# One inference step of a four-part decoder trunk on one core: float32 weight products in five matmuls per weight tile instead of six

## The chip, the cores and the metric

The program runs on one core of a Trainium2 chip. The metric is the device time of one execution in microseconds (us); lower is better. Three executions of the kernel before took 1680.46, 1684.72 and 1685.53 us, so the time before is 1684.72 us (median). A separate execution was profiled.

## The reference, cut to what matters

The reference is one step of a decoder with width 1024 for two groups of tokens that share the weights: one new sequence of 512 tokens, and 8 sequences with 8 new tokens each (64). All 576 tokens go through the same weight products.

```python
# layer 0
proj = rmsnorm(h) @ w_in                       # 1024 -> 4096: q, forget, value, gate
h = h + hgrn2_recurrence(...) * silu(g) @ w_o  # 8 heads of 128
h = h + conv_ffn(rmsnorm(h))                   # 1024 -> 2*2816 -> 1024
# shared keys and values, per-head log-forget
k, v, fl = split(rmsnorm(h) @ w_kvf)           # 1024 + 1024 + 16 columns
# layer 1
q, gate = split(rmsnorm(h) @ w_qg)             # 1024 + 1024
h = h + (softmax(q k' + c_q - c_k) v * sigmoid(gate)) @ w_o   # 16 heads of 64
h = h + conv_ffn(rmsnorm(h))

def conv_ffn(h):
    u, gate = split(h @ w_in)
    a = conv_b + sum(ext(u)[:, j:j+T] * conv_w[j] for j in range(3))
    return (silu(a) * gate) @ w_out
```

The 8 small sequences attend to 512 cached keys and values each, in pages of 128 that a table of page numbers names, and to their own new keys.

## The kernel before, in words

Activations lie transposed in SBUF: features on the 128 partitions, the 576 tokens (T) along the free axis, in 8 tiles of features (DT). All is float32, and the weight products are made from two float32r operands each, a high part and a rest: w_hi and w_lo of the weights, xh and xl of the activations.

**Weights.** A block of weights is 128 output features by up to 8 tiles of 128 input features. There are 217 blocks in one fixed order: B_MIX (32, four for each recurrence head), B_WO0 (8), B_FI0 (44, value u and gate in turn), B_FO0 (24, three for each output tile, with 8, 8 and 6 weight tiles), B_KV (17: one block whose 16 real columns are the log-forget logits, then key and value in turn), B_QG (16: query and gate in turn), B_WO1 (8), B_FI1 (44), B_FO1 (24). SyncE loads them into four buffers. ScalarE makes w_hi (hi, L436) and VectorE makes w_lo (lo, L793), with two buffers each; a split may start once the block two places earlier is used up (block_done).

**Products** (gemm, L1482 to L1503). TensorE accumulates a tile of 128 by 576 in one of two pairs of PSUM banks (acc), 288 tokens (HALF) in each bank. For each weight tile it runs w_hi with xl, w_lo with xh and w_hi with xh, each for both halves, so six matmuls of 288 columns (L1499). A tile may start when the one two places earlier has been read out (evac).

**Read-out.** VectorE empties a tile in one instruction of 576 columns, or three in the first FFN product:

```python
nc.vector.tensor_tensor(halves(dst), acc[:, tp, :, 0:HALF], halves(rms[:]), ALU.mult).then_inc(done, 1)   # scaled, L806
nc.vector.tensor_tensor(halves(tile_of(h, m)), halves(tile_of(h, m)), acc[:, tp, :, 0:HALF], ALU.add)     # add_h, L1031
```

**A pair of the first FFN product** (pair, 22 in each layer, DVE from L1046 on). Block b is u, block b+1 the gate. VectorE scales u (L1056, L1057, L1059), ScalarE starts the convolution (L593) and then splits w_hi for block b+2 (L436), VectorE makes its w_lo (L793) and adds the two other taps (L1070, L1072, twice), ScalarE takes the silu (L597) and splits w_hi for block b+3, GpSimd multiplies the silu with rms (L1399) while VectorE makes w_lo for b+3, VectorE multiplies with the gate (L1080), ScalarE rounds the product to gh (L600), and VectorE subtracts it to get glo (L1084). VectorE does these in this order and only then takes the next pair.

**The recurrence** (mixer) is pipelined over heads: the four products of head t, the decayed products of head t-1 (many small matmuls, grow and take on VectorE) and the output of head t-2, woven by hand. The four tiles of a head are scaled as gr, fr, qr and vT.

**Keys, queries, attention.** In the key and value part each pair has two products, the transposes of the values and a mean over head pairs (L1682). In the attention (att, 8 steps of two heads, and one sample sequence in each) SyncE loads 2 MB of key pages into Kd, a bias row NC, a bias B and 2 MB of value pages into Vd for each sample; VectorE takes row maxima (L1205) and scales (L1218), ScalarE takes the exponentials (L708), TensorE transposes (L1748) and multiplies. The key pages of sample 0 are fetched before the last blocks of B_QG are used up. The first 288 tokens of the first two tiles of B_WO1 are multiplied while the last sample is still in work.

Of the kernel before, what the change touches and what calls it, by code (L numbers as in the profile page):

```python
# [34 lines left out]
HALF = T // 2  # L35
DT = 8
# [14 lines left out]
B_MIX, B_WO0, B_FI0, B_FO0, B_KV, B_QG, B_WO1, B_FI1, B_FO1 = 0, 32, 40, 84, 108, 125, 141, 149, 193  # L51
T_MIX, T_WO0, T_FI0, T_FO0, T_KV, T_QG, T_WO1, T_FI1, T_FO1 = 0, 32, 40, 84, 92, 109, 125, 133, 177
N_BLOCKS = 217


C_ID, C_MEAN, C_HEAD, C_PAIR, C_REP, C_HALF, C_BLK, C_KEEP, C_KEEPC, C_OWN = 0, 128, 256, 384, 512, 640, 642, 650, 1226, 1802
N_CONST = 1804
# [30 lines left out]
def build(nc, d):  # L88
    ctx = ExitStack()
    with ctx:  # L90
# [9 lines left out]
        xh = sb("xh", [P, DT, T], F32R)  # L100
        xl = sb("xl", [P, DT, T], F32R)
# [9 lines left out]
        eps = sb("eps", [P, 1])  # L111
        base = (nc.sbuf_base + 63) // 64 * 64
# [18 lines left out]
        oh = mx("oh", [P, DT, T], F32R)  # L131
        ol = mx("ol", [P, DT, T], F32R)
# [22 lines left out]
        gh = ff("gh", [P, FT, T], F32R)  # L155
        glo = ff("glo", [P, FT, T], F32R)
# [8 lines left out]
        x2h = kv("x2h", [P, DT, T], F32R)  # L165
        x2l = kv("x2l", [P, DT, T], F32R)
        k_at = kv.at
        KT = kv("KT", [P, DT, T])
        Vt = kv("Vt", [P, NCH, 8 * P])
        Vst = kv("Vst", [P, 8 * P])  # L170
        q_at = kv.at
        QT = kv("QT", [P, DT, T])
# [6 lines left out]
        gate_log = kv("gate_log", [P, T])  # L179
# [5 lines left out]
        rep16 = t1("rep16", [FOX, P])  # L185
        assert t1.at <= q_at + DT * T * 4
        t2 = Region("kvu", q_at + DT * T * 4)
        vT2 = t2("vT2", [P, 2, T])
        t3 = Region("dec", x_at)
        Kd = t3("Kd", [P, PAGES, 8 * P])  # L190
# [3 lines left out]
        Og = t3("Og", [P, P]); B = t3("B", [P, T]); NC0 = t3("NC0", [P, 2, P])  # L194
# [4 lines left out]
        Pr = t4("Pr", [P, 2, 2, SEQ])  # L199
        PT = t4("PT", [P, 2, 2, NCH, P])  # L200
        Vd = t4("Vd", [P, PAGES, 8 * P]); Pd = t4("Pd", [P, T])
        assert t4.at <= base + 2 * DT * T * 4, t4.at - base
        ah = Region("ao", k_at)("ah", [P, DT, T], F32R)
        al = Region("ao", q_at)("al", [P, DT, T], F32R)
# [5 lines left out]


# [6 lines left out]
        def unit_bank(i, s):  # L218

            return (units.index((i, s)) + 1) % 2  # L220
# [13 lines left out]
        def tile_no(s, a):  # L234
# [6 lines left out]
        hi_done, lo_done, block_done, evac = sem("hi_done"), sem("lo_done"), sem("block_done"), sem("evac")  # L241
# [19 lines left out]
            "ld_kv", "pg_in", "cl_in", "fx_ok", "fb_ok", "fe_t", "flf_ok", "c16_ok", "f_out", "c_scan", "rep_ps", "c_ok", "c_dram")]  # L261
        gq_ok, kr_ok, ksq_ok, km_ps, kln_ok, krk_ok, kn_ok, v2_ok, v2_ps, vt_ok = [sem(n) for n in (
# [35 lines left out]
        def _(sp):  # L298
# [52 lines left out]
            for dst, src in ((pair_mean[:], d["consts"][:, C_PAIR:C_PAIR + P]),  # L351
                             (half_col[:], d["consts"][:, C_HALF:C_HALF + 2]),
                             (own_col[:], d["consts"][:, C_OWN:C_OWN + 2]), (keep_c[:], d["consts"][:, C_KEEPC:C_KEEPC + T]),
                             (rep16[:], d["consts"][0:FOX, C_REP:C_REP + P])):
                sp.dma_start(dst, src).then_inc(ld_kv, 16)
# [14 lines left out]
            load(Pos(B_KV + 16), d["w_kv"][16])  # L370
# [61 lines left out]
        def _(act):  # L432
# [141 lines left out]
            def ffn(layer, b_in, b_out, g_next, n_norm, h_base, s_base):  # L574

                n_h0 = h_base
                for m in range(DT):
                    if m:
                        hi(Pos(b_in - 8 + m + 1))
                    out_tile(m, n_h0 + m + 1, None, s_base + m, G_FFN + 8 * layer)  # L580
                hi(Pos(b_in + 1))
                stats(n_norm)
                nc.scalar.preload_act_table_set("silu_and_others")
                def pair(k, i):
# [15 lines left out]
                    nc.scalar.activation(tile_of(gh, f), sil[:], ACT.Copy).then_inc(gh_ok, 1)  # L600
# [26 lines left out]
            def key_norm(src, p, n, split=None):  # L627
# [3 lines left out]
                if split is not None:  # L631
                    hi(split)
                act.wait_ge(km_ps, n + 1)
# [13 lines left out]
            hi(Pos(B_KV + 2))  # L647
            act.wait_ge(fb_ok, 1)
            nc.scalar.activation(fe[:], fx[:], ACT.Abs).then_inc(fe_t, 1)
            act.wait_ge(fe_t, 1)  # L650
            nc.scalar.activation(fe[:], fe[:], ACT.Exp, scale=-1.0).then_inc(fe_t, 1)
            act.wait_ge(fe_t, 2)
            nc.scalar.activation(fe[:], fe[:], ACT.Ln, bias=1.0).then_inc(fe_t, 1)

            def kv_pair(k, p, i, step, first):
                if not first:
                    hi(Pos(B_KV + 2 + 2 * k, i, step))
                    value_out(p - 1, p - 1)
                gain_hi(x2h, p, G_MIX + DT)
                hi(Pos(B_KV + 3 + 2 * k, i, step))  # L660
# [21 lines left out]
            def qg_pair(k, p, i, step, last=False):  # L682
# [4 lines left out]
                key_norm(QT, p, p + 8, None if last else Pos(B_QG + 3 + 2 * k, i, step))  # L687
# [5 lines left out]
            with act.Fori(1, 3) as i:  # L693
                qg_pair(0, 2 * i, i, 4)
                qg_pair(1, 2 * i + 1, i, 4)
            qg_pair(0, 6, 3, 4)
            qg_pair(1, 7, 3, 4, True)


            def att(i):  # L700
                cur, prev = i < NSEQ, i > 0

                def ex(s, a):

                    x, w, n, at = tile_no(s, a), P * (NCH - s), 3 * i + min(s, 2), tile_at(s)
                    act.wait_ge(mx_ok, 8 * i + (x + 1 if s < 2 else 6 + 2 * a))
                    wait(act, t_ps, 2 * n - 2)
                    nc.scalar.activation(Pr[:, n % 2, a, at:at + w], acc[:, unit_bank(i, min(s, 2)), a, at:at + w], ACT.Exp,  # L708
                                         scale=-1.0, bias=nm[:, x:x + 1], accum_out=rs[:, x:x + 1]).then_inc(ex_ok, 1)
# [1262 lines left out]
```

## Time and profile before

| what | value |
|---|---|
| median of three executions | 1684.72 us |
| the profiled execution: device time | 1679.2 us |
| the profiled execution: span on the core | 1677.6 us |
| mean granted TensorE clock, share of 2.4 GHz | 0.982 |
| TensorE matmul busy (PE) | 1626.1 us, 97% |
| TensorE weight load busy (PEld) | 1551.8 us, 92% |
| VectorE busy (DVE) | 853.1 us, 51% |
| ScalarE busy (ACT) | 617.2 us, 37% |
| GpSimd busy (POOL) | 289.2 us, 17% |

PE is matmul on TensorE, PEld its weight loads (they overlap PE), DVE is VectorE, ACT is ScalarE, POOL is GpSimd, SP is SyncE, which issues the transfers. L1499 is a line of the kernel. "<-" behind an idle time names what ended it. The chain of waits is followed back from the last instruction, at each step to what released it.

### The profile page before, as it was taken

The numbers are of one execution on the slowest core, as the hardware profiler recorded it, in microseconds if no ns is written. First come the engines' busy times: TensorE is split into PE (matmuls) and PEld (weight loads), VectorE is DVE, ScalarE is ACT, GpSimd is POOL, SyncE is SP. The second block draws the span as 40 slices with busy tenths as digits, with TensorE's granted clock in tenths as the row PEclk, the third lists the DMA queues.
The fourth block names the chain that finished last, engine by engine and source line by source line (L and its number), as shares of the span: only waits on it lengthen the run. The fifth ranks groups of instructions, "written<-read, shape, count | busy, mean of one in ns | idle before, by whom it ended". The sixth has DMA issues, their size and how long they took to land.

```text
span 1677.6 us, 36444 instructions
## 1 busy us (share of the span) xinstructions
PE 1626.1 (97%) x14346; PEld 1551.8 (92%) x14346; DVE 853.1 (51%) x1506; ACT 617.2 (37%) x979; POOL 289.2 (17%) x356
## 2 busy tenths in 40 slices
PE   7999999979999999999999999888999999999997
PEld 7999999869999999999999999655799999999997
DVE  6666776634555555423343444566445555554221
ACT  6344443324333333322233345555343333333110
POOL 1222222212222222100000100122022222221000
PEclk9999999979999999999999999999999999999999
DMA  5222222212222222222333334489422222222330
GB/s 199 77 79 79 79 78 81 77 53 80 88 82 81 79 84 88 76 90 82 94 109 121 125 97 145 141 324 319 160 80 87 77 87 75 88 83 88 104 95 30
DMA packets 52019, 174.34 MB, mean 104 GB/s; under 512 B 6930, under 2 KB 8354, under 8 KB 51922
## 3 DMA queue, kind: packets, MB, share of 16 engines
q1 hardware_dynamic: 46994, 155.83, 28.7%
q0 software_dynamic: 4928, 17.12, 2.9%
q8 instruction: 72, 1.18, 0.3%
q14 instruction: 25, 0.20, 0.0%
HBM read 160.36 MB, written 12.57 MB: 103 GB/s over the span
## 4 chain that ended last, share of the span: by engine, by line
PE 72%; issue 2%; DMA 2%; DVE 1%; ACT 1%; SPq 1%; POOL 0%; DVEq 0%; ACTq 0%; POOLq 0%
PE acc L1499 67%; DMA dec_B<-c_samp 2%; PE aux L1682 1%; PE aux L1748 1%; PE acc L1780 1%; SPq L377 1%; PE aux L1803 1%; PE aux L1761 0%; PE acc L1731 0%; PE aux L1543 0%; ACT att_Pr L708 0%; DVE att_Pr L1218 0%; DVE w_lo L793 0%; PE aux L1594 0%; ACT w_hi L436 0%
## 5 line engine op out<-in xcount | busy, mean ns | idle before, releaser
L1499 PE MATMUL acc<-xl,w_hi 128*128 128x288 f32 x2176 | 483.5, 304 | 8.5 <-DVE w_lo L977 8.5
L1499 PE MATMUL acc<-xh,w_hi 128*128 128x288 f32 x2176 | 468.2, 297 | 0.0
L1499 PE MATMUL acc<-xh,w_lo 128*128 128x288 f32 x2176 | 468.2, 297 | 0.0
L793 DVE TENSOR_TENSOR w_lo<-w_raw,w_hi 128x1024 fp32r<-128x1024 f32 (+1 forms) x216 | 282.4, 1308 | 330.3 <-ACT w_hi L436 328.7
L1499 PEld LDWEIGHTS acc<-xl,w_hi 128*128 128x128 f32 x2176 | 352.5, 190 | 18.1 <-DVE w_lo L977 8.5
L1499 PEld LDWEIGHTS acc<-xh,w_hi 128*128 128x128 f32 x2176 | 352.9, 190 | 0.0
L1499 PEld LDWEIGHTS acc<-xh,w_lo 128*128 128x128 f32 x2176 | 352.6, 190 | 0.0
L436 ACT ACTIVATE w_hi<-w_raw 128x1024 fp32r<-128x1024 f32 (+1 forms) x216 | 223.4, 1034 | 266.7 <-PE acc L1499 234.7
L1499 PE MATMUL acc<-ffn_glo,w_hi 128*128 128x288 f32 x704 | 151.1, 295 | 0.0
L1499 PE MATMUL acc<-ffn_gh,w_lo 128*128 128x288 f32 x704 | 149.8, 293 | 0.0
L1499 PE MATMUL acc<-ffn_gh,w_hi 128*128 128x288 f32 x704 | 148.9, 293 | 0.0
L1499 PEld LDWEIGHTS acc<-ffn_gh,w_lo 128*128 128x128 f32 x704 | 112.8, 188 | 0.0
L1499 PEld LDWEIGHTS acc<-ffn_gh,w_hi 128*128 128x128 f32 x704 | 112.4, 187 | 0.0
L1499 PEld LDWEIGHTS acc<-ffn_glo,w_hi 128*128 128x128 f32 x704 | 111.9, 187 | 0.0
L1399 POOL TENSOR_TENSOR ffn_sil<-ffn_sil,rms 128x576 f32<-128x576 f32 x44 | 63.3, 1439 | 255.1 <-ACT ffn_sil L597 255.1
L593 ACT ACTIVATE ffn_a<-ffn_u,gains 128x512 f32<-128x512 f32 x88 | 50.5, 621 | 110.7 <-DVE ffn_u L1059 110.7
L597 ACT ACTIVATE ffn_sil<-ffn_a 128x576 f32<-128x576 f32 x44 | 30.2, 686 | 142.3 <-DVE ffn_a L1072 142.3
L600 ACT ACTIVATE ffn_gh<-ffn_sil 128x576 f32 (+1 forms) x44 | 30.2, 686 | 107.4 <-DVE ffn_sil L1080 107.4
L1070 DVE SCALAR_TENSOR_TENSOR ffn_a<-ffn_u,gains,ffn_a 128x512 f32<-128x512 f32 x88 | 65.8, 748 | 6.0 <-DVE ffn_a L1072 1.7
L1319 POOL TENSOR_TENSOR ssq<-ssq,sq 128x576 f32<-128x576 f32 x21 | 30.1, 1433 | 223.0 <-ACT sq L621 129.8
L1031 DVE TENSOR_TENSOR h<-h,acc 128x576 f32<-128x576 f32 x32 | 24.1, 754 | 72.6 <-PE acc L1499 72.6
L799 DVE SCALAR_TENSOR_TENSOR xl<-h,gains,xh 128x576 fp32r<-128x576 f32 x32 | 39.1, 1223 | 36.1 <-ACT xh L449 36.1
(252 smaller groups left out, 2128.1 us busy)
## 6 DMA issues: line engine op xcount, KB each, us to landing
w_raw<-w_fi_in SPq DMA_DIRECT2D x88, 512.0 KB, 3.5
w_raw<-w_fo_in SPq DMA_DIRECT2D x32, 512.0 KB, 3.5
dec_Kd<-cache_k_in SPq DMA_DIRECT2D x32, 512.0 KB, 5.5
att_Vd<-cache_v_in SPq DMA_DIRECT2D x32, 512.0 KB, 5.7
w_raw<-w_mix_in SPq DMA_DIRECT2D x31, 512.0 KB, 3.6
w_raw<-w_kv_in SPq DMA_DIRECT2D x17, 512.0 KB, 3.6
w_raw<-w_o_in SPq DMA_DIRECT2D x16, 512.0 KB, 3.6
w_raw<-w_qg_in SPq DMA_DIRECT2D x16, 512.0 KB, 3.5
```

The source lines that it names most:

```text
L377: sp.dma_start(Kd[:, j, :], row_of(d["cache_k"], at[j])).then_inc(kd_in, 16)
L436: nc.scalar.activation(w_hi[:, pos.slot % SPL, 0:width], w_raw[:, pos.slot, 0:width], ACT.Copy)\
L593: nc.scalar.activation(dst, src, ACT.Identity, scale=col_of(gains, cw + 2 * FT + f), bias=col_of(gains, G_CB + FT * layer + f)).then_inc(c ...
L597: nc.scalar.activation(sil[:], a_[:], ACT.Silu).then_inc(sil_ok, 1)
L600: nc.scalar.activation(tile_of(gh, f), sil[:], ACT.Copy).then_inc(gh_ok, 1)
L793: nc.vector.tensor_tensor(w_lo[:, pos.slot % SPL, 0:width], w_raw[:, pos.slot, 0:width], w_hi[:, pos.slot % SPL, 0:width].bitcast(F32), AL ...
L799: nc.vector.scalar_tensor_tensor(out=tile_of(dst, m), in0=tile_of(h, m), scalar=col_of(gains, g + m), in1=tile_of(src_hi, m).bitcast(F32), ...
L1031: nc.vector.tensor_tensor(halves(tile_of(h, m)), halves(tile_of(h, m)), acc[:, tp, :, 0:HALF], ALU.add)\
L1070: nc.vector.scalar_tensor_tensor(out=a_[:, 0:SEQ], in0=u[:, j:j + SEQ], scalar=w, in1=a_[:, 0:SEQ], op0=ALU.mult, op1=ALU.add)
L1319: nc.gpsimd.tensor_tensor(ssq[:], ssq[:], sq[:], ALU.add).then_inc(ssq_done, 1)
L1399: nc.gpsimd.tensor_tensor(sil[:], sil[:], rms[:], ALU.mult).then_inc(silr_ok, 1)
L1499: mm = nc.tensor.matmul(dst[:, hf, 0:HALF], W[:, sp_, 128 * (j0 + j):128 * (j0 + j) + 128], X[:, kt, HALF * hf:HALF * hf + HALF], start=(f ...
```

## The change

Each weight tile takes five matmuls instead of six, of 320, 256, 320, 320 and 512 columns. The tokens are cut at 320 (TA) instead of 288: the first 320 lie in the upper part of the first bank, the other 256 (TB) at the start of the second. The high and the low operand lie in one tensor, so that w_hi runs with both for the last 256 tokens in one matmul of 512 columns; the share of the low operand lands in the upper half of the second bank and must be added at the read-out. Every read-out thus takes more instructions:

```diff
+TA, TB = 320, 256
-                    for n, (W, X) in enumerate(((w_hi, rl), (w_lo, rh), (w_hi, rh))):
-                        for hf in hfs:
-                            mm = nc.tensor.matmul(dst[:, hf, 0:HALF], W[:, sp_, ...], X[:, kt, HALF * hf:HALF * hf + HALF], ...)
+                    if 0 in parts:
+                        nc.tensor.matmul(to_a, lo_w, x[:, 0, t:t + TA], start=begin, stop=False)
+                    if 1 in parts and not begin:
+                        nc.tensor.matmul(to_b, lo_w, x[:, 0, t + TA:t + T], start=False, stop=False)
+                    if 0 in parts:
+                        nc.tensor.matmul(to_a, hi_w, x[:, 1, t:t + TA], start=False, stop=False)
+                        mm = nc.tensor.matmul(to_a, hi_w, x[:, 0, t:t + TA], start=False, stop=end)
+                    if 1 in parts:
+                        mm = nc.tensor.matmul(to_bb, hi_w, x[:, :, t + TA:t + T], start=begin, stop=end)
...
+            def emptied(dst, banks, n, factor, tile, done):
+                nc.vector.tensor_tensor(rest[:, n], banks[:, 1, TB:2 * TB], factor[:, TA:T], ALU.mult)
+                nc.vector.tensor_tensor(dst, tokens_of(banks), factor, ALU.mult).then_inc(added, 1)
+                dve.wait_ge(added, tile + 1)
+                nc.vector.sem_inc(evac, 1)
+                nc.vector.tensor_tensor(dst[:, TA:T], dst[:, TA:T], rest[:, n], ALU.add).then_inc(done, 1)
...
-                nc.vector.tensor_tensor(halves(dst), acc[:, tp, :, 0:HALF], halves(rms[:]), ALU.mult).then_inc(done, 1)
+                emptied(dst, acc[:, tp], tp, rms[:], b - more, done)
...
# add_h
+                nc.vector.tensor_tensor(hm, hm, tokens_of(acc[:, tp]), ALU.add).then_inc(added, 1)
+                dve.wait_ge(added, tile + 1)
+                nc.vector.tensor_tensor(hm[:, TA:T], hm[:, TA:T], acc[:, tp, 1, TB:2 * TB], ALU.add).then_inc(h_ok, 1)
...
# u of a pair of the first FFN product
-                    nc.vector.tensor_tensor(u[:, 2:2 + HALF], acc[:, tp, 0, 0:HALF], rms[:, 0:HALF], ALU.mult)
-                    nc.vector.tensor_tensor(u[:, 2 + HALF:2 + SEQ], acc[:, tp, 1, 0:SEQ - HALF], rms[:, HALF:SEQ], ALU.mult)
+                    nc.vector.tensor_tensor(rest[:, tp], acc[:, tp, 1, TB:2 * TB], rms[:, TA:T], ALU.mult)
+                    nc.vector.tensor_tensor(u[:, 2:2 + SEQ], ut[:, 0:SEQ], rms[:, 0:SEQ], ALU.mult)
+                    nc.vector.tensor_tensor(us[:, :, 2:], by_seq(ut[:, SEQ:T]), by_seq(rms[:, SEQ:T]), ALU.mult).then_inc(added, 1)
+                    dve.wait_ge(added, t_in + 2 * f + 1)
+                    nc.vector.sem_inc(evac, 1)
+                    nc.vector.tensor_tensor(u[:, 2 + TA:2 + SEQ], u[:, 2 + TA:2 + SEQ], rest[:, tp, 0:SEQ - TA], ALU.add)
+                    nc.vector.tensor_tensor(us[:, :, 2:], us[:, :, 2:], by_seq(rest[:, tp, SEQ - TA:TB]), ALU.add).then_inc(u_ok, 1)
...
-                    nc.vector.tensor_tensor(halves(sil[:]), acc[:, 1 - tp, :, 0:HALF], halves(sil[:]), ALU.mult).then_inc(prod_ok, 1)
+                    emptied(a_[:], acc[:, 1 - tp], 1 - tp, sil[:], t_in + 2 * f + 1, prod_ok)
```

Further parts:

```diff
# the block of the log-forget logits goes (B_KV has 16 blocks); instead, grouped and not split
+            def logits():
+                pe.wait_ge(wg_ok, 1)
+                for hf in range(2):
+                    for j in range(2):
+                        for g in range(4):
+                            mm = nc.tensor.matmul(aux[32 * g:32 * g + 32, 2 + hf, 0:HALF], w_log[:, kt, :],
+                                                  h[:, kt, HALF * hf:HALF * hf + HALF], start=(j == 0), stop=(j == 1),
+                                                  tile_position=(0, 32 * g))
+            def group_sums():
+                for hf in range(2):
+                    mm = nc.tensor.matmul(aux[0:FOX, 2 + hf, 0:HALF], group_sum[:], fxg[:, HALF * hf:HALF * hf + HALF], ...)
...
# output projections: the split of a block comes ahead of the residual work of the tile before (ACT; DVE likewise)
-                    if m:
-                        hi(Pos(b_in - 8 + m + 1))
+                    hi(Pos(b_in - 8 + m + 2))
                     out_tile(m, n_h0 + m + 1, None, s_base + m, G_FFN + 8 * layer)
-                hi(Pos(b_in + 1))
...
# attention: the first scores stand inside the last product of B_QG, and their softmax before its read-out
+            qg_pair(1, 7, 3, 4, {2: first_score})
...
# SyncE: the key pages of sample 0 are asked for after B_QG (Kd has changed places with Pr and PT)
-            key_pages(0)
             for j in range(4):
                 load(Pos(B_WO1 + j), d["w_o1"][j])
             sp.wait_ge(block_done, B_WO1)
+            key_pages(0)
             value_pages(0)
...
# TensorE, step 7 of the attention: sample_scores(7) comes after pv(7, 1) and turns(7, 2) instead of before
```

The early part of the first two tiles of B_WO1 takes 320 tokens (three matmuls) and leaves two matmuls for later; before, 288 tokens and three matmuls of each.

## Rows read from the trace of the kernel before

**Rows 1.** The page, part 1: busy us (share of the span) xinstructions of each engine.

```profile
PE 1626.1 (97%) x14346; PEld 1551.8 (92%) x14346; DVE 853.1 (51%) x1506; ACT 617.2 (37%) x979; POOL 289.2 (17%) x356
```

**Rows 2.** Busy time by stage: stretch, length, engines (instructions), granted clock, DMA share, GB/s.

```profile
413.00:690.00 277.00, 277.00 (x2076) 276.72 (x2075) 150.06 (x240) 98.00 (x133) 61.43 (x87) 1.00 0.26 82
...
1060.00:1188.00 128.00, 110.57 (x1438) 72.16 (x1437) 86.95 (x298) 74.04 (x218) 30.29 (x54) 0.95 0.79 284
```

**Rows 3.** The chain of waits: start us, us, what; products and a norm matmul.

```profile
413.29 0.97 PE aux L1512 x4
414.26 421.12 PE acc L1499 x3168
...
963.27 12.69 PE acc L1499 x96
```

**Rows 4.** VectorE's timeline: one pair of the first FFN product, layer 0.

```profile
593.57 0.46 DVE L1056 TENSOR_TENSOR ffn_u<-acc,rms 128x288 f32<-128x288 f32 x1 [0.71 <-PE acc L1499]
...
594.24 0.22 DVE L1059 TENSOR_TENSOR ffn_u<-acc,rms 128x64 f32<-128x64 f32 x1
596.76 1.23 DVE L793 TENSOR_TENSOR w_lo<-w_raw,w_hi 128x1024 fp32r<-128x1024 f32 x1 [2.31 <-ACT w_hi L436]
...
601.64 1.64 DVE L793 TENSOR_TENSOR w_lo<-w_raw,w_hi 128x1024 fp32r<-128x1024 f32 x1 [1.70 <-ACT w_hi L436]
603.21 0.74 DVE L1080 TENSOR_TENSOR ffn_sil<-acc,ffn_sil 128x576 f32<-128x576 f32 x1
604.92 0.76 DVE L1084 TENSOR_TENSOR ffn_glo<-ffn_sil,ffn_gh 128x576 f32 x1 [0.97 <-ACT ffn_gh L600]
606.37 0.46 DVE L1056 TENSOR_TENSOR ffn_u<-acc,rms 128x288 f32<-128x288 f32 x1 [0.68 <-PE acc L1499]
```

**Rows 5.** ScalarE's timeline in the same pair.

```profile
594.63 1.15 ACT L593 ACTIVATE ffn_a<-ffn_u,gains 128x512 f32<-128x512 f32 x2 [2.69 <-DVE ffn_u L1059]
...
599.98 0.69 ACT L597 ACTIVATE ffn_sil<-ffn_a 128x576 f32<-128x576 f32 x1 [3.25 <-DVE ffn_a L1072]
...
604.08 0.69 ACT L600 ACTIVATE ffn_gh<-ffn_sil 128x576 f32 x1 [2.47 <-DVE ffn_sil L1080]
```

**Rows 6.** VectorE's timeline: the first two pairs of layer 0.

```profile
415.80 0.45 DVE L1056 TENSOR_TENSOR ffn_u<-acc,rms 128x288 f32<-128x288 f32 x1 [4.12 <-issue]
...
427.67 0.45 DVE L1056 TENSOR_TENSOR ffn_u<-acc,rms 128x288 f32<-128x288 f32 x1
```

**Rows 7.** The chain of waits: small and grouped matmuls.

```profile
348.34 1.69 PE aux L1586 x16
...
1091.23 2.17 PE acc L1780 x64
```

**Rows 8.** Groups by line and shape: busy us, mean ns of one, idle before.

```profile
L825 DVE TENSOR_TENSOR mix_qd<-mix_qd,mix_dk 128x256 f32<-128x256 f32 x32 | 13.2, 414 | 0.0
```

**Rows 9.** VectorE's timeline: an instruction that waits for the one before it.

```profile
839.87 0.51 DVE L1124 TENSOR_SCALAR kvt_fx<-kvt_fx,gains 16x576 f32<-16x576 f32 x1 [0.16 <-DVE kvt_fx L1121]
```

**Rows 10.** VectorE's timeline in the recurrence: qr, and vT of one head.

```profile
218.25 0.76 DVE L806 TENSOR_TENSOR mix_qr<-acc,rms 128x576 f32<-128x576 f32 x1
...
225.56 0.76 DVE L806 TENSOR_TENSOR mix_vT<-acc,rms 128x576 f32<-128x576 f32 x1 [1.02 <-PE acc L1499]
```

**Rows 11.** The chain of waits at the two output projections.

```profile
361.73 0.77 DVE h L1031
...
363.78 1.05 ACT w_hi L436
...
366.13 47.17 PE acc L1499 x336
...
1204.04 0.77 DVE h L1031
...
1208.44 44.73 PE acc L1499 x336
```

**Rows 12.** TensorE's timeline at the start of the attention.

```profile
1064.80 1.94 PE L1748 MATMUL aux<-ident,att_Pr 128*128 128x128 f32 x8 [2.49 <-DVE att_Pr L1218]
```

More of the change, by code:

```diff
@@ L632, in key_norm @@
                     hi(split)
+                if between is not None:
+                    between()
                 act.wait_ge(km_ps, n + 1)
@@ L680, in gate_exp, with qg_pair @@
                 nc.scalar.activation(tile_of(GT, p), tile_of(GT, p), ACT.Exp).then_inc(gt_ok, 1)
-            def qg_pair(k, p, i, step, last=False):
+            def qg_pair(k, p, i, step, last=False, between=None):
                 if isinstance(p, int) and p == 0:
@@ L686, in qg_pair @@
                 hi(Pos(B_QG + 2 + 2 * k, i, step))
-                key_norm(QT, p, p + 8, None if last else Pos(B_QG + 3 + 2 * k, i, step))
+                key_norm(QT, p, p + 8, None if last else Pos(B_QG + 3 + 2 * k, i, step), between)
                 if not last:
@@ L1133, in kv_pair @@
             def kv_pair(k, p, i, step, first):
-                b = B_KV + 1 + 2 * p
+                b = B_KV + 2 * p
                 if not first:
-                    lo(Pos(B_KV + 2 + 2 * k, i, step))
-                key_raw(KT, p, p, b, (T_KV + 1) % 2)
+                    lo(Pos(B_KV + 1 + 2 * k, i, step))
+                    if isinstance(p, int) and p == 1:
+                        gate_sums()
+                key_raw(KT, p, p, b, T_KV % 2)
+                if first:
+                    grouped_logits()
@@ L1159, in _, with qg_pair @@
             dve.wait_ge(gq_ok, 1)
-            def qg_pair(k, p, i, step, last=False):
+            def qg_pair(k, p, i, step, last=None):
                 b = B_QG + 2 * p
@@ L1481, in _, with gemm @@
         def _(pe):
-            def gemm(pos, tile, tp, kts, rh, rl, first=True, last=True, wait_x=None, mid=None, j0=0, part=False, hfs=(0, 1),
+            def gemm(pos, tile, tp, kts, x, first=True, last=True, wait_x=None, mid=None, j0=0, part=False, parts=(0, 1),
                      ready=None, dst=None):
@@ L1694, in kv_pair @@
+            def kv_pair(k, p, i, step):
+                first, second = [isinstance(p, int) and p == n for n in (0, 1)]
+                if first:
+                    logits()
+                else:
+                    gemm(Pos(B_KV + 2 * k, i, step), T_KV + 2 * p, T_KV % 2, range(DT), flat(xx))
+                    if second:
+                        pe.wait_ge(fb_ok, 1)
+                    elif k == 0:
                         pe.wait_ge(c_ok, 1)
                     turn_v(1 - k, p - 1)
-                gemm(Pos(B_KV + 2 + 2 * k, i, step), T_KV + 2 + 2 * p, T_KV % 2, range(DT), xh, xl)
@@ L1697, in kv_pair @@
-                if isinstance(p, int) and p == 0:
-                    pe.wait_ge(ld_kv, 80)
+                gemm(Pos(B_KV + 1 + 2 * k, i, step), T_KV + 1 + 2 * p, (T_KV + 1) % 2, range(DT), flat(xx))
+                if first:
                     pe.wait_ge(rms_done, 3)
-                    pe.wait_ge(c16_ok, 1)
-                    nc.tensor.matmul(aux[:, 2, 0:NS], rep16[:], c16[:, SEQ:T], start=True, stop=True).then_inc(rep_ps, 1)
+                    group_sums()
                 key_mean(p)
+                if second:
+                    wait(pe, vt_ok, 2)
+                    sample_sums()
```

441 lines of the change are left out of this document (225 added, 216 removed).

## The prediction, made before the change was run

> **What bounds the kernel now.** I read the engines' shares first: TensorE is busy 97% of the span, VectorE 51% [rows 1]. Then the stages: in the first FFN product TensorE is busy for all of its 277 us, VectorE for 150; only the attention leaves TensorE idle, 17 of 128 us [rows 2]. The chain of waits agrees: 3168 weight matmuls follow one another for 421 us with nothing between [rows 3]. So what TensorE streams sets the time outside the attention, and the question for each stage is how much later another engine may be before that ends. An average of 51% cannot say that; the order of one pair can. In the first FFN product VectorE starts u at 593.57, ends its last instruction of the pair (glo) at 604.92 + 0.76 = 605.68, and starts the next u at 606.37, released by TensorE after 0.68 us [rows 4]. The path through the pair is therefore 12.11 us long in a period of 12.80: the idle times in it (2.31, 1.70, 0.97 us) are not reserves, since each is ended by a ScalarE instruction that itself waited for VectorE (2.69, 3.25 and 2.47 us of idle ended by DVE) [rows 4, 5]. The first pair shows the same from the other side: there no wait for TensorE stands before the second u, and the two starts are 427.67 - 415.80 = 11.87 us apart [rows 6]. The reserve is 0.7 us per pair, the narrowest in the kernel.
>
> **Products.** 96 matmuls take 12.69 us [rows 3], so a weight tile takes 793 ns for its six. Its 1728 columns at 2.4 GHz (granted clock 1.00 [rows 2]) are 720 ns; 73 ns are left, 12.2 for each matmul. The new tile has 320 + 256 + 320 + 320 + 512 = 1728 columns too, so the stream stays and only the excess can shrink. Bounds: nothing, if the excess goes with columns; nearly all, if it is a trait of this shape, for the unsplit float32 norm matmuls have 0.97 us in four records, 242.5 ns each for 240 ns of columns [rows 3]. Weight loads are not the floor: 16 loads of 128 columns with 8-column matmuls take 1.69 us, 106 ns each [rows 7], less than 256 columns need (107). I take one excess per matmul, since each comes with its own weight load: 781 ns, 12.2 less. This is worth something only where TensorE sets the pace: second FFN products 2 x 8 x 22 = 352 tiles, keys and values 128, queries and gates 128, output projections about 112; 720 x 12.2 ns = **-8.8 us**.
> The Trainium skill (TensorE: Matmul & The Clock Gate, "Back-to-back issue gap") gives N/2.4 + 2.5 ns as the isolated gap of a warm matmul, 122.5 ns for 288 columns; for these products the trace disagrees, with 132. By that rule the new tile would take 733 ns, and the sum below would be 35 us lower.
>
> **Read-out in the first FFN product.** u: today three instructions of 0.37, 0.30 and 0.22 us from start to start or to the end, 0.89 in all [rows 4]. New: rest of 256 columns, then 512, then 64, the wait for its own result, an add of 192 and one of 64. A 256-column instruction is 414 ns alone [rows 8], and behind another about 0.08 less, as the starts of u show (0.46 long, 0.37 apart). So 0.34 + 0.60 + 0.22 + 0.16 (the wait with its release [rows 9]) + 0.26 + 0.22 = 1.80: +0.91. Product with the gate: today 0.74; new 0.34 + 0.74 + 0.16 + 0.42 = 1.66: +0.92. Both lie wholly in the 12.11 us path, since u goes before the ScalarE start of the convolution and the product before gh and glo. New path 12.11 + 1.83 = 13.94, against 12.50 that TensorE needs (16 x 0.781). The first FFN product becomes bound by the VectorE loop; what waits is TensorE, for w_lo of block b+2 (made 0.9 us later than now) and for the emptied bank. Per period +1.14 us against today, 21 periods in each layer: +48; at the end of each layer TensorE runs ahead of the last pair's tail and regains about 1 us, since the second FFN product has 16 weight tiles (12.5 us) before it needs the last glo: **+46 us**. Bounds: if the waits are free and the short adds overlap wholly, +1.4 per pair and 13.5: +27; if loop and register instructions now hidden in the 0.7 us come on top, 14.1: +53.
>
> **Read-out elsewhere.** +0.9 us where the wait was hidden, +0.67 in the recurrence, where a wait of the same kind is already paid behind each tile and only moves. Keys, values, queries and projections: behind a tile's end stand, before the split that the next block but one needs, a read-out (1.66), one instruction of full width (some 0.8) and w_lo itself (1.23), 3.7 of the 6.3 us that TensorE has for the block between; nothing, and if this cover were gone, 0.9 for each of some 45 tiles. Recurrence: qr is taken with no idle before it, so VectorE runs behind there, while before vT it has waited 1.02 us for TensorE [rows 10]. fr and qr put 1.34 us into this path; reserve 1.02, of which the small matmuls inside take part. I take 0.55 us of stall per head for seven heads, less what TensorE gains (32 x 12.2 ns = 0.4): **+1**, and +0.5 for the drained tail after the last head. Below: -3 (all hidden); above: +14 (rival). Last residual add: 0.16 + 0.42, **+0.6**.
>
> **Logits.** The block goes: 48 matmuls, half of 12.69 us, -6.35. New are 16 matmuls of 288 columns in unsplit float32, four side by side. Two whole ones take 0.97 [rows 3], so four rounds cost 1.94 if four really run together; the sample scores bear it out: 32 such grouped matmuls in 64 records take 2.17 us [rows 7], where one after another the 16 with 256 columns alone would take 16 x 0.43. The group sums are two more, 0.97. Sum **-3.4**; if they ran singly, +2.4. The extra VectorE and ScalarE work of the logits lies beside the products of the first two pairs. SyncE issues one 512 KB load less and two small ones more, all landed before the norm.
>
> **Splits ahead of the residual.** After the first tile of a projection TensorE waits from 361.73 to 366.13 and from 1204.04 to 1208.44 [rows 11], behind residual, square and gain. New: w_hi 1.05 [rows 11], w_lo 1.23, hand-overs 0.15: 2.43, -1.95 at the first. At the second TensorE has the rest of the other tile, 768 columns x 8 = 2.76 us, which covers it: -1.65, -0.4 for the shorter rest of the first tile, +0.65 for early parts of 320 instead of 288 columns: -1.4. **-3.3**.
>
> **Attention.** Today TensorE stands idle 2.49 us before its first transposes, behind the first softmax [rows 12]. With the scores inside the last product the softmax runs beside five weight tiles; that idle time goes, but the second scores now come behind the transposes, and I keep **-2.2** (between 0 and -3.5). The key pages of sample 0, 2 MB, are now asked for after the product: at the stage's 284 GB/s they take 7.4 us, and their use comes after the first step, some 14 us on (a step is 128/8 = 16 us); if they were late, +2. Afterwards transfers (79% busy [rows 2]) set the step as now. sample_scores(7) behind the transposes: 0, the bias it needs lands no earlier.
>
> **Sum.** -8.8 + 46 + 1.5 + 0.6 - 3.4 - 3.3 - 2.2 = +30.4. The profiled execution took 1679.2 us, so it would take 1709.6; the median of the three was 5.5 above it, so the median to expect is **1715**. About 0.3% (5 us) is what a measurement can tell from no change.
>
> **Rivals.** (A) The excess goes with columns: products give nothing, +39, **1724**. For it: 12 ns is 10% of every 288-column stream. Against: weight loads come one with each matmul. (B) Faster: the VectorE loop does not bind. It decides at 12.50 us: the added instructions must lengthen the path by less than 0.4 us instead of 1.8, by hiding in the three ScalarE waits. Then the stage runs at TensorE's 12.50, 42 x 0.30 = -12.6 instead of +46: -28, **1657**. Against it stands that each of these waits hangs on VectorE itself. (C) The excess of the new shapes is that of the norm matmuls, 2.5 ns [rows 3]: 720 + 5 x 2.5 = 732.5 ns a tile, 720 x 60 ns = -43.5 instead of -8.8, in all -4, **1681**; the first FFN product stays where VectorE puts it. For it: the shape changes. Against: 288 columns in these operands never came near it. The Trainium skill's gap formula, named above, is this rival's rule. (D) The recurrence becomes bound by VectorE too: four tiles x 0.67 less 0.7 of reserve, 2 us for each of seven heads, **1728**. That it does not do what it says: the five matmuls and the read-out are plain in the code; no chance.
>
> **How the numbers follow.** Forecast 0.50, A 0.23, B 0.10, C 0.07, D 0.10. The forecast's own bounds are 1696 (loop 13.5) to 1723. The range 1688 to 1732 leaves out B and C. Faster: B and half of C's spread, 0.15; within 0.3%: the rest of C and the low edge, 0.07; slower 0.78.
>
> **What would show it.** In the first FFN product u starts 13.9 us apart, with no wait for TensorE before u, and TensorE idle 1.4 us per pair, waiting for w_lo; the second FFN products at 781 ns per weight tile; first rows of the attention 2 us closer. Wrong, if u starts stay at or under 12.8 apart (B), or if a weight tile takes 793 (A) or 735 (C).

## The result, and the profile after

| what | before | after |
|---|---|---|
| median, same session | 1682.59 us (4 runs) | 1716.62 us (4 runs, 1716.23 to 1719.64) |
| the profiled execution | 1679.2 us | 1719.64 us |
| span on the core | 1677.6 us | 1718.1 us |
| mean granted clock | 0.982 | 0.980 |

After over before is 1.0212 (95% interval 1.0196 to 1.0229): 34 us slower. The profiled execution of after lies 3.0 us above its median and that of before 3.4 below, so the two traces differ by 40.4 us. Part 1 of the page of after (engines, as in [rows 1]):

```profile
PE 1629.9 (95%) x12638; PEld 1456.9 (85%) x12638; DVE 985.1 (57%) x1842; ACT 620.5 (36%) x978; POOL 296.0 (17%) x356
```

TensorE works about as long as before, with 12% fewer instructions; VectorE has 132 us more. The share says little again; the stage says it. Windows of after: a stretch of the recurrence, the first FFN product of layer 0, and the attention, as in [rows 2] (stretch, length, engines, granted clock, DMA share, GB/s):

```profile
80.00:100.00 20.00, 19.91 (x261) 15.82 (x260) 14.60 (x33) 7.87 (x13) 4.84 (x4) 0.91 0.19 58
...
416.00:710.00 294.00, 277.20 (x1709) 255.40 (x1708) 177.87 (x320) 95.44 (x129) 61.32 (x85) 1.00 0.24 75
...
1082.00:1210.00 128.00, 110.17 (x1422) 71.77 (x1421) 82.43 (x290) 72.00 (x212) 28.24 (x53) 0.92 0.85 302
```

In the first FFN product TensorE now stands idle 17 of 294 us, where it had no gap. VectorE's timeline of one pair, against [rows 4]:

```profile
597.85 0.42 DVE L1070 TENSOR_TENSOR rest<-acc,rms 128x256 f32<-128x256 f32 x1
598.19 0.68 DVE L1071 TENSOR_TENSOR ffn_u<-acc,rms 128x512 f32<-128x512 f32 x1
598.78 0.21 DVE L1072 TENSOR_TENSOR ffn_u<-acc,rms 128x64 f32<-128x64 f32 x1
599.14 0.36 DVE L1075 TENSOR_TENSOR ffn_u<-ffn_u,rest 128x192 f32<-128x192 f32 x1
599.41 0.22 DVE L1076 TENSOR_TENSOR ffn_u<-ffn_u,rest 128x64 f32<-128x64 f32 x1
601.95 1.22 DVE L808 TENSOR_TENSOR w_lo<-w_raw,w_hi 128x1024 fp32r<-128x1024 f32 x1 [2.31 <-ACT w_hi L447]
...
608.37 0.41 DVE L820 TENSOR_TENSOR rest<-acc,ffn_sil 128x256 f32<-128x256 f32 x1
608.71 0.74 DVE L821 TENSOR_TENSOR ffn_a<-acc,ffn_sil 128x576 f32<-128x576 f32 x1
609.59 0.42 DVE L824 TENSOR_TENSOR ffn_a<-ffn_a,rest 128x256 f32<-128x256 f32 x1
611.00 0.76 DVE L1097 TENSOR_TENSOR ffn_gg<-ffn_a,ffn_gg 128x576 f32 x1 [0.99 <-ACT ffn_gg L609]
611.68 0.42 DVE L1070 TENSOR_TENSOR rest<-acc,rms 128x256 f32<-128x256 f32 x1
```

The next u (its rest at 611.68) starts right behind glo; the wait for TensorE is gone. The pair takes 13.83 us, u 1.78 (forecast 1.80), the product 1.64 (1.66), and the three waits for ScalarE are those of before. ScalarE's timeline shows what stands in the first of them, and TensorE's waits (in us, times, longest; between 440 and 690 us) where the time is lost:

```profile
599.82 1.15 ACT L602 ACTIVATE ffn_a<-ffn_u,gains 128x512 f32<-128x512 f32 x2 [2.82 <-DVE ffn_u L1076]
600.87 1.04 ACT L447 ACTIVATE w_hi<-w_raw 128x1024 fp32r<-128x1024 f32 x1
```
```profile
PE acc L1530 <- DVE w_lo L808: 15.0, 18, 0.9
```

So TensorE waits 0.8 us in each pair for w_lo, as the prediction said of the place, but not the 1.4 us that it gave.

Where the 40.4 us came in, read as the difference of the same instruction's start in the two traces, beside the forecast's terms cut at the same places. The last query is taken as a mark and not the last gate: in after, matmuls of the first scores stand inside the product of the last gate, which puts that gate's read-out 1.2 us later, whatever the products take. (In after, gr and a query start 0.3 us behind the first instruction of their read-out, so 0.3 us of the first row belongs to the second, and 0.3 us more came off up to the first query than its row says.)

| stretch, up to | forecast | measured |
|---|---|---|
| recurrence, last gr | +1.0 | +7.3 |
| output projection, first u | -2.1 | -4.3 |
| first FFN product, first residual add behind it | +23 | +21.4 |
| second FFN product, last residual add | -2.1 | -0.8 |
| keys, values, logits, first query | -5.0 | -3.0 |
| queries and gates, last query | -1.5 | -0.7 |
| last gate, attention and projection, first u | -4.4 | -1.2 |
| first FFN product, layer 1 | +23 | +22.2 |
| second FFN product, layer 1 | -2.1 | -0.9 |
| end | +0.6 | +0.4 |
| sum | +30.4 | +40.4 |

### The profile page after: what moved, and what is told of

It reads as the page before. It is cut to its first block and busy times, and to the rows that moved or that the text cites. A ratio compares the mean times of both kernels' runs of the same rounds, so it can differ in the third digit from the quotient of the medians.

```text
span 1718.1 us, 33431 instructions
## 1 busy us (share of the span) xinstructions
PE 1629.9 (95%) x12638; PEld 1456.9 (85%) x12638; DVE 985.1 (57%) x1842; ACT 620.5 (36%) x978; POOL 296.0 (17%) x356
## 5 line engine op out<-in xcount | busy, mean ns | idle before, releaser
L1537 PE MATMUL acc<-xx,w_hi 128*128 128x512 f32 x1080 | 428.1, 396 | 0.0
L1530 PE MATMUL acc<-xx,w_lo 128*128 128x320 f32 x1080 | 357.6, 331 | 43.8 <-DVE w_lo L808 35.1
L1534 PE MATMUL acc<-xx,w_hi 128*128 128x320 f32 x1080 | 338.3, 313 | 0.0
L1535 PE MATMUL acc<-xx,w_hi 128*128 128x320 f32 x1080 | 335.9, 311 | 0.0
L1532 PE MATMUL acc<-xx,w_lo 128*128 128x256 f32 x945 | 268.9, 285 | 0.0
L1530 PEld LDWEIGHTS acc<-xx,w_lo 128*128 128x128 f32 x1080 | 204.7, 190 | 72.2 <-issue 40.4
L1534 PEld LDWEIGHTS acc<-xx,w_hi 128*128 128x128 f32 x1080 | 208.2, 193 | 2.0
L1532 PEld LDWEIGHTS acc<-xx,w_lo 128*128 128x128 f32 x945 | 180.1, 191 | 34.3 <-issue 2.9
L1535 PEld LDWEIGHTS acc<-xx,w_hi 128*128 128x128 f32 x1080 | 208.3, 193 | 0.0
L1537 PEld LDWEIGHTS acc<-xx,w_hi 128*128 128x128 f32 x1080 | 204.8, 190 | 0.0
L1537 PE MATMUL acc<-ffn_gg,w_hi 128*128 128x512 f32 x352 | 138.4, 393 | 0.0
L1530 PE MATMUL acc<-ffn_gg,w_lo 128*128 128x320 f32 x352 | 109.4, 311 | 1.8 <-DVE w_lo L808 1.8
L1535 PE MATMUL acc<-ffn_gg,w_hi 128*128 128x320 f32 x352 | 108.8, 309 | 0.0
L1534 PE MATMUL acc<-ffn_gg,w_hi 128*128 128x320 f32 x352 | 108.5, 308 | 0.0
L1532 PE MATMUL acc<-ffn_gg,w_lo 128*128 128x256 f32 x336 | 93.5, 278 | 0.0
```

What stands on the lines that cost most here:

```text
L1530: nc.tensor.matmul(to_a, lo_w, x[:, 0, t:t + TA], start=begin, stop=False)
L1532: nc.tensor.matmul(to_b, lo_w, x[:, 0, t + TA:t + T], start=False, stop=False)
L1534: nc.tensor.matmul(to_a, hi_w, x[:, 1, t:t + TA], start=False, stop=False)
L1535: mm = nc.tensor.matmul(to_a, hi_w, x[:, 0, t:t + TA], start=False, stop=end)
L1537: mm = nc.tensor.matmul(to_bb, hi_w, x[:, :, t + TA:t + T], start=begin, stop=end)
```

## The experiments

The variants are built from the kernel after the change with a switch for each stage (FIVE): off, a tile takes six matmuls (cut at 320 and 256) and VectorE empties it in one instruction, u in two. Ratios are to runs of the kernel before on the same chip; each has 4 to 6 runs, e8 one, and rows of before are in the groups.

**e1: is it the read-out?** In the first FFN product only:

```diff
-                    if FIVE["fi"]:                       # u: rest, two parts, wait, two adds
+                    if False:                            # u: two parts
...
-                    emptied(a_[:], ..., t_in + 2 * f + 1, prod_ok, FIVE["fi"], n + 1)
+                    emptied(a_[:], ..., t_in + 2 * f + 1, prod_ok, False, n + 1)
```

> Five matmuls everywhere, but in the first FFN product the share of the low operand for the last 256 tokens is left out at the read-out (not scaled into rest, not added), so u and the gated product lack it; the read-outs are again two instructions for u and one for the product. Theory (VectorE's loop sets the pair): its path falls back to about 12.1 us, below what TensorE needs (16 weight tiles of 788 to 794 ns, about 12.7 us), so u starts are 12.7 us apart instead of 13.84 and the kernel takes 1716.6 - 42 x 1.13 = 1669 us. Rival (TensorE's new stream, or the loads, set the pair, the read-out only looks late): u starts stay at 13.8 us, 1716 us.

1665.45 us, ratio 0.9911 (0.9891 to 0.9931). u starts 12.69 us apart, and before u stands a wait for TensorE again. The theory stands.

```profile
577.33 0.69 DVE L1091 TENSOR_TENSOR ffn_u<-acc,rms 128x512 f32<-128x512 f32 x1 [0.64 <-PE acc L1561]
...
590.02 0.69 DVE L1091 TENSOR_TENSOR ffn_u<-acc,rms 128x512 f32<-128x512 f32 x1 [0.65 <-PE acc L1561]
```

**e2: can the loop be shortened instead?**

```diff
+                    hi(Pos(b_in + 2 * k + 2, i, 4))
                     act.wait_ge(u_ok, n + 1)
                     ...                                # start of the convolution
-                    hi(Pos(b_in + 2 * k + 2, i, 4))
```

> Nothing left out; in each pair of the first FFN product ScalarE splits w_hi of block b+2 before the start of the convolution instead of after it. Theory: VectorE can make w_lo right behind u instead of waiting for u, convolution start and split in turn; its path of 13.84 us becomes 1.8 to 2.3 us shorter (about 11.8), TensorE sets the pair with 12.7 us, 1716.6 - 42 x 1.13 = 1669 us. Rival 1 (the split cannot start earlier since the block two places back is used up no sooner than u is ready, and ScalarE then starts the convolution later by its 1.04 us): pair 13.3 us or more, 1694 us or more. Rival 2: something other than this loop sets the pair: 1716 us.

1668.47 us, ratio 0.9924 (0.9909 to 0.9939). VectorE's timeline of a pair:

```profile
581.53 0.42 DVE L1083 TENSOR_TENSOR rest<-acc,rms 128x256 f32<-128x256 f32 x1 [0.71 <-PE acc L1561]
...
583.44 1.23 DVE L809 TENSOR_TENSOR w_lo<-w_raw,w_hi 128x1024 fp32r<-128x1024 f32 x1
...
588.97 1.23 DVE L809 TENSOR_TENSOR w_lo<-w_raw,w_hi 128x1024 fp32r<-128x1024 f32 x1 [2.13 <-ACT w_hi L448]
...
592.75 0.76 DVE L1116 TENSOR_TENSOR ffn_gg<-ffn_a,ffn_gg 128x576 f32 x1 [0.99 <-ACT ffn_gg L610]
594.22 0.42 DVE L1083 TENSOR_TENSOR rest<-acc,rms 128x256 f32<-128x256 f32 x1 [0.71 <-PE acc L1561]
```

The first wait of 2.31 us is gone; the path is 592.75 + 0.76 - 581.53 = 11.98 us, all five read-out instructions included, and TensorE sets the pair with 12.69. Two opposite edits, one that takes work off VectorE and one that only moves ScalarE's, give the same pair: the loop through both engines was the cause.

**e3: what are the products and read-outs worth together?** All switches off (the matmuls are written out for a stage whose switch is off):

```diff
+FIVE = {"mix": False, "wo": False, "fi": False, "fo": False, "kv": False, "qg": False}
...
+                        nc.tensor.matmul(to_b, hi_w, x[:, 1, t + TA:t + T], start=False, stop=False)
+                        mm = nc.tensor.matmul(to_b, hi_w, x[:, 0, t + TA:t + T], start=False, stop=end)
-                        mm = nc.tensor.matmul(to_bb, hi_w, x[:, :, t + TA:t + T], start=begin, stop=end)
```

> Nothing left out; six matmuls (320 or 256 columns) and the short read-outs everywhere, with the grouped logits, the splits ahead of the residual, the attention's order and the memory layout of the change kept. Theory (products and read-outs together cost 38 to 41 us, the other parts give 6 back): 1676 us by the terms read off the trace against before (logits -2.6, projections -4.5, attention +1.1), 1670 us by the terms read against after; pair 12.8 us; a weight tile 792 to 793 ns. Rival (the moved parts cost something too, since the stages after the first FFN product end later): 1683 us or more.

1665.27 us, ratio 0.9899 (0.9879 to 0.9918): 51 us faster than the kernel after, 15 faster than before, and lower than either sum said. The pair is 12.80 us as expected, but the second FFN product was not 792 ns per weight tile. Residual adds of that stage (durations, then first and last start), before, after and e3:

```profile
L1031 DVE TENSOR_TENSOR h<-h,acc x8: 753/754/755, 707.0 to 829.2; 128x576 f32<-128x576 f32 x8
```
```profile
L1043 DVE TENSOR_TENSOR h<-h,acc x8: 753/754/755, 731.4 to 852.7; 128x576 f32<-128x576 f32 x8
```
```profile
L1050 DVE TENSOR_TENSOR h<-h,acc x8: 755/755/755, 704.7 to 824.9; 128x576 f32<-128x576 f32 x8
```

Seven tiles of 22 weight tiles take 122.17 us before (793 ns each), 121.33 after (788), 120.16 in e3 (780). Six matmuls beat five here. TensorE's timeline in that stage, one weight tile of after and of e3:

```profile
731.99 0.31 PE L1530 MATMUL acc<-ffn_gg,w_lo 128*128 128x320 f32 x1
732.14 0.28 PE L1532 MATMUL acc<-ffn_gg,w_lo 128*128 128x256 f32 x1
732.26 0.31 PE L1534 MATMUL acc<-ffn_gg,w_hi 128*128 128x320 f32 x1
732.41 0.31 PE L1535 MATMUL acc<-ffn_gg,w_hi 128*128 128x320 f32 x1
732.55 0.39 PE L1537 MATMUL acc<-ffn_gg,w_hi 128*128 128x512 f32 x1
732.79 0.31 PE L1530 MATMUL acc<-ffn_gg,w_lo 128*128 128x320 f32 x1
```
```profile
730.25 0.30 PE L1549 MATMUL acc<-ffn_gg,w_lo 128*128 128x320 f32 x1
730.39 0.28 PE L1551 MATMUL acc<-ffn_gg,w_lo 128*128 128x256 f32 x1
730.51 0.31 PE L1553 MATMUL acc<-ffn_gg,w_hi 128*128 128x320 f32 x1
730.66 0.31 PE L1554 MATMUL acc<-ffn_gg,w_hi 128*128 128x320 f32 x1
730.80 0.28 PE L1558 MATMUL acc<-ffn_gg,w_hi 128*128 128x256 f32 x1
730.92 0.28 PE L1559 MATMUL acc<-ffn_gg,w_hi 128*128 128x256 f32 x1
731.03 0.30 PE L1549 MATMUL acc<-ffn_gg,w_lo 128*128 128x320 f32 x1
```

From start to start the matmul of 512 columns takes 0.24 us, the two of 256 together 0.23: merging them saves nothing here, and its excess is as large as that of two. In the first FFN product, on the same places, it does save a little: five matmuls take 12.69 us a pair (e1, e2), six 12.80.

**e4: the recurrence alone with six.** Only the switch "mix" is off.

> Nothing left out; six matmuls and one-instruction read-outs in the four products of each head alone, five everywhere else. Theory (the longer read-outs cost the recurrence 6 us: some 2 us as stall, some 4 us because two heads more run at the lower clock): the first residual add comes 5 to 6 us earlier, 1711 us, and heads two and six are short again (38.5 and 39.1 us instead of 40.8). Rival (the clock of the heads falls for another reason, and the read-outs are hidden): 1715 to 1716 us.

1709.78 us, ratio 1.0169 (1.0150 to 1.0188), 7 us less than after. From the first gr to the last, before, after and e4:

```profile
L806 DVE TENSOR_TENSOR mix_gr<-acc,rms x8: 757/758/758, 38.3 to 312.4; 128x576 f32<-128x576 f32 x8
```
```profile
L821 DVE TENSOR_TENSOR mix_gr<-acc,rms x8: 745/748/749, 38.5 to 319.7; 128x576 f32<-128x576 f32 x8
```
```profile
L821 DVE TENSOR_TENSOR mix_gr<-acc,rms x8: 756/758/758, 39.9 to 315.8; 128x576 f32<-128x576 f32 x8
```

From one gr to the next a head takes 40.6 us with short read-outs and 41.2 with long ones, or, where the clock stays up, 39.1 and 39.6 to 39.8. So the five matmuls with their read-outs cost 0.6 us a head in either case; the switch turns both, and no run parts them. How many heads are short changes: two before, in e1 and in e7, none after or in e2, one in e4. Over all profiles with this token cut or that of before, the nine with short read-outs have one or two, the four with long ones none, none, two and two. The same stretch of before, as in the window of after above, shows it:

```profile
80.00:100.00 20.00, 20.00 (x287) 17.38 (x286) 15.90 (x38) 9.77 (x15) 4.74 (x4) 1.00 0.20 58
```

Half of my expectation fell: the short heads do not come back with short read-outs, and e1 has two with the long ones.

**e5: the better form in each stage.** ScalarE's order is that of e2, and

```diff
+FIVE = {"mix": False, "wo": False, "fi": True, "fo": False, "kv": True, "qg": False}
```

> Nothing left out. Five matmuls only in the first FFN product and in keys and values, with ScalarE's split ahead of the convolution start; six with short read-outs in the recurrence, the output projections, the second FFN product, queries and gates. Theory: the terms add, from the traces of the runs before: the six-matmul kernel's 1665.3 us less 2.8 us for each of two first FFN products (u of the first pair to the first residual add behind the last pair: 188.2 against 191.0 us) and 0.5 us for keys and values: 1659 us. Rival (in the first FFN product the five matmuls gain nothing once the loop is short, since their excess goes with columns): 1665 us.

1658.85 us, ratio 0.9864 (0.9843 to 0.9886): the terms add, to within 2 us. Against e6, which has six matmuls in those two stages and ran on the same chip, it is 4 us.

**e6: does the reorder gain by itself?** e3 with the order of e2.

> Nothing left out; the six-matmul kernel with ScalarE's split ahead of the convolution start and nothing else changed. Theory (VectorE's loop binds only with five matmuls; with six TensorE sets the pair at 12.80 us and the loop has 0.7 us of reserve): pair 12.80 us, 1665 us, no change. Rival (the reorder itself is worth something in any kernel, and the gain of the five-matmul kernel came from it rather than from a loop that had become too long): pair under 12.7 us, 1660 us or less.

1662.89 us, ratio 0.9899 (0.9880 to 0.9919), that of e3. The pair stays at 12.80 us: a shorter loop gains only where the loop binds.

**e7: the order of the attention.** Against the kernel after:

```diff
-            qg_pair(1, 7, 3, 4, {2: first_score})
+            qg_pair(1, 7, 3, 4)
+            first_score()
...
# VectorE: the read-out of the last gate comes ahead of the softmax of the first scores again
+                scaled(tile_of(GT, p), b + 1, ...)
                 if last is not None:
                     last()
-                scaled(tile_of(GT, p), b + 1, ...)
```

> Nothing left out; the kernel after the change with the first scores of the attention and their softmax behind the last product and its read-out again, instead of inside it. Theory (the idle time of 2.5 us before the first transposes comes back, and the transfers, asked for by the same events, move with it): from the read-out of the last gate tile to the last exponential of the attention 2 to 3 us more, 1719 us. Rival (the transfers of keys, values and biases alone set the length of the attention): 1716 to 1717 us, the same.

1720.76 us, ratio 1.0240 (1.0216 to 1.0265), against 1.0212 for the kernel after; the intervals overlap. From the last gate's read-out to the last exponential it took 127.1 us; with the new order eleven profiles of kernels with this attention give 117.7 to 124.7, 121.4 in the mean. But this mark moves with the order, by 1.2 us (8.5 us behind the last query's read-out in after, 7.3 in e7 and before). From the read-out of the last query, which stays, e7 takes 134.4 us, the eleven 126.2 to 133.2, 130.0 in the mean, and the two profiles of before 130.9 and 129.4. It points to the theory, but is one profile, and the two of before, with the old order as well, do not lie above the eleven.

**e8: the kernel before once more.**

> The kernel before once more, for a second profile: how much of the recurrence's and the attention's lengths varies from one execution to the next. Theory (heads of the recurrence take 40.6 us at the lower clock and 39.1 at full clock, and which heads are slow changes): the number of short heads differs from two, and the attention (last gate tile to last exponential, 123.6 us in the first profile) differs by some us, so that single profiles cannot price terms under 3 us there. Rival: both as in the first profile, and the differences belong to the change.

1682.72 us. The recurrence was as in the first profile, with the same two short heads; here I had expected otherwise. The attention took 122.1 instead of 123.6 us, and the first residual add came 23.7 instead of 19.9 us behind it.

**e9 and e10: the cut.** e3 with

```diff
-TA, TB = 320, 256
+TA, TB = 288, 288          # e9;  384, 192 in e10
```

> Nothing left out; the six-matmul kernel (e3) with its tokens cut at 288 and 288 instead of 320 and 256, as in the kernel before, everything else as in e3. Theory 1 (the unequal cut itself made e3's second FFN product faster, 780 ns per weight tile against 793): back to 793 ns, the seven tiles between first and last residual add of that stage 122.2 us instead of 120.2, and the kernel 4 to 5 us slower than e3's 1665, 1670 us. Theory 2 (the new places of the operands, both halves in one tensor, did it): 120.2 us and 1665 us. If both had a share, between.

> Nothing left out; as e3, with the tokens cut at 384 and 192. Theory 1 (the time of a matmul beyond its columns goes with its place and length, and unequal cuts are better): 780 ns per weight tile or less in the second FFN product, 120.2 us or less for the seven tiles. Theory 2 (it goes with columns at 0.449 ns each and 2 ns per matmul, as 256, 320 and 512 columns show for the five): 788 to 790 ns, 121.5 us, 1667 us. Rival (192 columns, 80 ns, lie below what a weight load needs, so that the loads of 106 ns set the pace there): 3 x 146 more than 384 columns' 3 x 172, about 3 x (106 + 172) = 834 ns, 128 us, and the kernel 30 us slower.

e9: 1660.15 us, ratio 0.9878 (0.9845 to 0.9911). The second FFN product went from 120.2 to 123.7 us, but the pair of the first fell to 12.50 us, 781 ns per weight tile (two starts of u in e9):

```profile
586.26 0.69 DVE L1091 TENSOR_TENSOR ffn_u<-acc,rms 128x512 f32<-128x512 f32 x1 [0.44 <-PE acc L1559]
...
598.76 0.69 DVE L1091 TENSOR_TENSOR ffn_u<-acc,rms 128x512 f32<-128x512 f32 x1 [0.43 <-PE acc L1559]
```

The same six matmuls of 288 columns take 781 ns in one stage and 803 in the other. Neither theory said that: no cut is better as such. e10: 1765.84 us, ratio 1.0491 (1.0471 to 1.0511), 860 ns per weight tile, 26 more than the rival of the short matmuls said. TensorE's timeline does not bear out its reason:

```profile
760.20 0.36 PE L1549 MATMUL acc<-ffn_gg,w_lo 128*128 128x384 f32 x1
760.39 0.25 PE L1551 MATMUL acc<-ffn_gg,w_lo 128*128 128x192 f32 x1
760.48 0.36 PE L1553 MATMUL acc<-ffn_gg,w_hi 128*128 128x384 f32 x1
760.68 0.34 PE L1554 MATMUL acc<-ffn_gg,w_hi 128*128 128x384 f32 x1
760.86 0.25 PE L1558 MATMUL acc<-ffn_gg,w_hi 128*128 128x192 f32 x1
760.95 0.28 PE L1559 MATMUL acc<-ffn_gg,w_hi 128*128 128x192 f32 x1
761.06 0.36 PE L1549 MATMUL acc<-ffn_gg,w_lo 128*128 128x384 f32 x1
```

From start to start two of the three short matmuls take 0.09 us, less than the 106 ns of a load, and two of the three long ones 0.19 to 0.20 instead of 172 ns. That the cut is slow is shown, why is not.

**e11: the cut by stage.** Six matmuls, e2's order, and a switch that is None for the first FFN product and for keys and values:

```diff
+        def cut_of(five):
+            return 288 if five is None else TA
```

> Nothing left out. Six matmuls everywhere with short read-outs and ScalarE's split ahead of the convolution start, the tokens cut at 288 in the first FFN product and in keys and values, at 320 elsewhere. Theory (each stage keeps the length it had in the trace with the same cut): from the six-matmul kernel with the split first (1662.9 us) 42 x (12.80 - 12.50) = 12.6 us less in the first FFN products and 1.7 us less in keys and values, 1649 us; from the kernel cut at 288 everywhere (1660.2 us) 8.1 us less in the second FFN products, 2.1 us in queries and gates and 1 us in the output projections, 1649 us as well. Rival (what one stage gains the next gives back, or the pair is then set by something other than TensorE): 1655 us or more.

1646.84 us, ratio 0.9807 (0.9781 to 0.9832), 33 us faster than before and the best of all; pair 12.50, second FFN product 120.17 us.

**e12: is it where the operand lies?** e3 with one line more:

```diff
+        ff("pad", [P, 32])
         gg = ff("gg", [P, 2, FT, T], F32R)
```

> Nothing left out; as e3 (six matmuls, cut at 320), with the operand of the second FFN product and what lies behind it in its region moved by 32 columns (128 bytes per partition). Theory 1 (the time beyond the columns depends on where operands lie): the seven tiles of the second FFN product change from 120.2 us by over 0.5 us, to somewhere between 118 and 124 us, while the first FFN product keeps its pair of 12.80 us. Theory 2 (the cut and the shape alone decide it): 120.2 us, and the kernel at e3's 1665 us.

```profile
L1051 DVE TENSOR_TENSOR h<-h,acc x8: 753/754/755, 703.7 to 825.8; 128x576 f32<-128x576 f32 x8
```

The seven tiles take 122.18 us instead of 120.16, 793 ns per weight tile again, and the pair of the first FFN product stays at 12.80. 1667.88 us, ratio 0.9920 (0.9898 to 0.9942). What else moved lies behind the operand and is no part of this stage's products, so the place of the operand alone moves the stream by 13 ns per weight tile.

## Why the prediction was right, and where its terms were not

**Read-out in the first FFN product** (forecast +46): right in mechanism and size, 21.4 + 22.2 = +43.6. The path was 13.83 us against 13.94. TensorE without the loop needs 12.69 us, not 12.50, but the loop hides that. Rival B is refuted by the pair, and by e1 and e2, which bring 48 to 51 us of the kernel back.

**Products** (forecast -8.8): the step that failed is "one excess per matmul". Between the marks the five matmuls gave -0.8 and -0.9 in the second FFN products (5.5 ns per weight tile, not 12.2), -0.4 in five key pairs, and -0.7 in seven query and gate pairs. Rival A was nearer, but its reason, excess per column, fell as well: e9 and e12 have the same columns in the same number of matmuls and 781 to 803 ns. The place of the moving operand counts (e12), and the change moved it too; the cut counts as well (e9), but it also moves the tile in PSUM, and no run parts the two; on the same places six matmuls (e3) beat five by 1.2 us in a second FFN product, while in the first they lose (12.80 against 12.69 us a pair). Rival C's 732.5 ns came nowhere; by the Trainium skill (TensorE: Matmul & The Clock Gate, "Back-to-back issue gap") the isolated gap of 288 columns would be 122.5 ns. The shortest mean over a weight tile's six is 130 here (e9, first FFN product), so the trace disagrees.

**Recurrence** (forecast +1): under-sized. I had 0.55 us of stall a head less 0.4 that the products gain, 0.15; a head got 0.6 us longer, 4.2 for seven. The other 3 us are two heads that ran at the lower clock in after and not in before. e1 and e7 have the same long read-outs and two short heads each, so the read-outs do not bring this about by themselves; whether they make it likelier, four profiles cannot tell. It is part of why the profiles differ by 40 us and the medians by 34. Rival D asked for 2 us a head; it got 0.6.

**Logits** (-3.4): -2.7 from the last residual add to the third key tile; the 16 grouped matmuls (32 records) took 2.15 us for the 1.94 forecast. **Splits ahead**: -4.3 at the first projection for -2.1 with its other terms, so this part gave some 2 us more than I took. It scatters: from the last gr to the first u 103.4 and 103.3 us in the profiles of before, 99.1 in after, and 96.5 to 96.6 in e1, e2 and e7, whose code there is that of after. **Attention** (-2.2): the idle time before the first transposes went as forecast, but a new one of 3.12 us stands where the second scores' softmax is late (TensorE's timeline of after, against [rows 12]):

```profile
1081.02 1.04 PE L1813 MATMUL aux<-ident,dec_Pr 128*128 128x128 f32 x8
...
1088.13 1.54 PE L1813 MATMUL aux<-ident,dec_Pr 128*128 128x128 f32 x6 [3.12 <-DVE dec_Pr L1232]
```

The stage's length scatters by 7 us between profiles with the same attention, more than the term. From the last query to the last exponential the mean of the eleven (130.0 us) is that of the two of before (130.9 and 129.4), and e7 lies 4.4 us over it: these profiles show neither the sign nor the size of the term. What the later key pages cost was not tried, since their place is in use until the products of queries and gates end. **Last add**: +0.4 for +0.6.

**The number.** 1715 was forecast and 1716.6 measured, but the terms miss the traces by 10 us (+30.4 for +40.4). The base hid it: I carried the 5.5 us between the profiled execution and the median of before over to after, where the profile lay on the other side. The large term was right; the agreement to 2 us is luck.

## What to carry to other kernels

Before work is added to an engine with spare time, add up the path through one period in order, waits included: 0.7 us of reserve, not 49% of idle time, was what VectorE had. A loop that binds can be shortened by order alone: ScalarE's split moved ahead of one instruction gave back 48 us. Fewer, longer matmuls gained 0.1 us a pair in one stage and lost 1.2 us in another, on the same places; a token cut chosen for each stage by its measured pace gave 16 us (e11 against e6).

## What was not expected of the hardware

The time of float32r matmuls beyond their columns depends on where the moving operand lies and on the cut, from 780 to 803 ns for 1728 columns in six matmuls, at granted clock 1.00. 128 bytes of shift made 780 into 793. Why was not found; the places of the weights were not varied, and that of the tile in PSUM only together with the cut. Matmuls of 192 columns between those of 384 cost 860 ns for the same columns.
